# Eight cores, a decoder layer with two attention branches and product-key experts: another order of the jobs up to the first residual, one order for each engine

## The chip, the cores and the metric

The kernel runs on the eight cores of one Trainium2 chip. A core has five engines, each with its own instruction queue that it works off in order: TensorE (PE, matmuls and the weight loads that go with them), VectorE (DVE), ScalarE (ACT), GpSimd (POOL) and SyncE (SP), which here only starts transfers. They meet through semaphores. Memory on the core is SBUF (128 partitions) and PSUM (eight banks, where matmuls write). The metric is the device time of the slowest core, in microseconds.

## What is computed

One layer over 256 tokens of width 1024. Everything up to `x1` is what the change is about:

```python
h = _rmsnorm(x, attn_norm)
proj = h @ w_in                       # 3360 columns: q_a, kv_a (6 x 128), gate_a, qkv_b (3 x 512), z_b, a_b, b_b
o_a = _nsa(...)                       # compressed, selected and window attention, gated and summed
o_b = _gdn(qkv_b, z_b, a_b, b_b, ...) # short convolution (4 taps), silu, gated delta rule
x1  = x + concatenate([o_a, o_b]) @ w_out
x2  = x1 + _peer(_rmsnorm(x1, ffn_norm), ...)  # 8 heads, top 16 of 128 x 128 keys, gather u and v rows
```

In `_gdn` a unit lower triangular matrix `m = A + I` has to be inverted for every head and block of tokens. In `_nsa` the compressed branch takes blocks of 32 tokens of k and v, adds a position table and sends them through a two-layer network (`cmp_w1`, gelu, `cmp_w2`).

## The kernel before

Each core ends up with 32 of the 256 tokens. It computes for itself all keys and values of the tokens up to its own (its tokens are always placed last in the 256), then attention and the delta rule for its 32 tokens, then x1, then the experts for its 32 tokens. The cores don't talk to each other.

The work until x1 and the routing behind it is a list of *jobs*. A job is one bank's worth of matmuls on TensorE, named by a tuple such as `("w32", 1)`. `job_list()` writes the list out by hand (line 147 on). Job number n uses PSUM bank n mod 8. TensorE runs the jobs in the order of the list: `begin` waits until the bank's last user has been evicted, `end` raises `ps_full`. VectorE, ScalarE and GpSimd each have a function `run(job)` with their share of a job (eviction, norms, exponentials), and they walk the same list (`TAKEN`, the list with its second and third job exchanged). All operations of VectorE and ScalarE for a job thus stand at that job's place in the queue.

The jobs that the change moves:

- `k`, `v`, `v1`: projections of the delta rule's keys and values, weights GK (four blocks of 256 columns, 1 MB each). `k` and `v` are pairs of 128 columns in one bank (32 matmul records in the trace, two per fp32 matmul); `v 0` is the pair of the first two value heads, `v1` the third and fourth head alone (16 records each, line 599). On VectorE each is followed by its short convolution (`conv`, lines 1082 and 1084), on ScalarE by its Silu.
- `kx`, `kvv`: keys and values of the selected and window branch, weights in one 2 MB load (`KVW[0]`), 16 records for each half of the tokens (line 615). `kv1` is the projection of the compressed branch's k and v and of the gates.
- `own` (line 621, 64 records, 4.2 MB): queries, gates and z of the own tokens. `gq` (line 628, 32 records, 2 MB): queries of the delta rule; `gqt` transposes them, and VectorE and ScalarE then run their convolution and Silu.
- `kvct`: transposes k and v for the compressed branch; `windows()` on VectorE (four operations, line 1187) lays out the blocks, `h1` (line 775, 64 records, both halves of W1, 2 MB each) and `h1t`, `c2k`, `c2v` are the two-layer network; `kct`, `sc`, `pct`, `oc` attend to it.
- `kk`, `kc`, `kq`: products of keys with keys and queries. `w32 n`, `p32 n` (n = 1 to 4, 64 records of 32x32 each, lines 681 and 688), `w5`, `p5` (lines 696, 705, 706), `w6`, `p6` (lines 713, 720) are the steps of the inversion: each needs the eviction of the one before. This is the chain of the delta rule, and it goes on with `r1` (line 729), `x`, `r0`, `og`.
- `kt`, `vtok`, `qt`, `s`, `pt`, `o`: transposes, scores, softmax and value products of attention. Between each two steps of the chain `job_list()` places such jobs as *fill*, so that TensorE has work while VectorE evicts the step.
- `ot`, `y` (line 836): output projection; `h2t` ends x1. After it come `q`, `qyt`, `sk` and the routing.

SyncE issues all weight loads into one SBUF buffer `W` (lines 402 to 434). The first list of 16.2 MB goes out without a wait; the later loads reuse parts of `W` and wait for the job that reads the old contents: W1[0] after `k 1`, W1[1] after `kvv 1`, WOUT (4.2 MB) after `own`, WQ[1] (4.2 MB) after `h1`, WQ[0] after `v1 1`.

Of the kernel before, what the change touches and what calls it, by code (L numbers as in the profile page):

```python
# [178 lines left out]
TAKEN = [JOBS[0], JOBS[2], JOBS[1], *JOBS[3:]]  # L179
# [15 lines left out]
def build(nc, dram, out_d):  # L195
    ctx = ExitStack()
    with ctx:
        def sem(name):
            return ctx.enter_context(nc.semaphore(name))
# [5 lines left out]
        GK = [W[:, A0 + i * DC * 256:A0 + (i + 1) * DC * 256].rearrange("p (c n) -> p c n", c=DC) for i in range(4)]  # L205
        W1 = [W[:, at:at + 4096].rearrange("p (m n) -> p m n", m=16) for at in (A0, C0)]
        OWNWT = W[:, B0:C0].rearrange("p (c j n) -> p c j n", c=DC, j=JJ)
        WOUT = W[:, B0:B0 + DC * D].rearrange("p (c n) -> p c n", c=DC)
        KVW = [W[:, C0:G0].rearrange("p (c n) -> p c n", c=DC), W[:, E0:W_COLS].rearrange("p (c n) -> p c n", c=DC)]
        GQW = W[:, G0:E0].rearrange("p (c n) -> p c n", c=DC)  # L210
        WQ = [W[:, lo:lo + DC * D].rearrange("p (c n) -> p c n", c=DC) for lo in (A0, C0)]
# [69 lines left out]
        SM = [take(S, CV_AT + 4 * S + u * S) for u in range(4)]  # L281
# [10 lines left out]
        SQQ = take(GH * OWN, QP_AT + 4 * QPW).rearrange("p (h t) -> p h t", h=GH)  # L292
        HG = KR[:, 0].rearrange("p h d -> p (h d)")[:, 0:2 * 2 * 2 * NC16].rearrange("p (c k n) -> p c k n", c=2, k=2)
        GQT, HS = (take(256, TMP2_AT + i * 256) for i in range(2))
# [59 lines left out]
        xt_in, kv_in, w1_in, wq_in = ([sem(f"{n}_in{i}") for i in range(2)] for n in ("xt", "kv", "w1", "wq"))  # L354
# [45 lines left out]
        def _(sp):  # L400
# [16 lines left out]
            sp.dma_start(OWNWT.rearrange("p c j n -> p (c j n)"), dram["own"]).then_inc(load_in["own"], 16)
            sp.dma_start(flat(GQW), dram["gq"]).then_inc(load_in["gq"], 16)
# [6 lines left out]
            full(sp, "kvv", 1)  # L425
            sp.dma_start(flat(W1[1]), dram["w1"][1]).then_inc(w1_in[1], 16)

# [119 lines left out]
        def _(pe):  # L547
# [28 lines left out]
            def run(job):  # L576
# [19 lines left out]
                elif kind == "v1":  # L596
                    pe.wait_ge(gk_in[3], 16)
                    for c in range(DC):
                        last = mm(b[:, 0:S], GK[3][:, c, T * P:(T + 1) * P], HT[:, c], start=c == 0, stop=c == DC - 1)  # L599
                    end(last)  # L600
                elif kind in ("k", "v"):
                    n = a[0] + (2 if kind == "v" else 0)
                    pe.wait_ge(gk_in[n], 16)
                    pe.wait_ge(s["ht_ready"], DC)
                    for i in range(2):
                        for c in range(DC):
                            last = mm(b[:, i * S:(i + 1) * S], GK[n][:, c, i * P:(i + 1) * P], HT[:, c], start=c == 0, stop=c == DC - 1)  # L607
                    end(last)
                elif kind in ("kx", "kvv", "kv1"):
                    n = int(kind == "kv1")  # L610
                    pe.wait_ge(kv_in[n], 16)
                    pe.wait_ge(s["ht_ready"], DC)
                    lo, hi = {"kx": (0, 256), "kvv": (256, 512), "kv1": (0, KV1W)}[kind]
                    for c in range(DC):
                        last = mm(b[:, 0:hi - lo], HT[:, c, T * P:(T + 1) * P], KVW[n][:, c, lo:hi], start=c == 0, stop=c == DC - 1)  # L615
# [288 lines left out]
        def _(act):  # L904
# [18 lines left out]
            def run(job):  # L923
                kind, *a = job
                T = a[-1] if a else 0
                b = bank(*job)
# [49 lines left out]
                elif kind == "v1":  # L976
                    act.wait_ge(s["conv_ready"], 4 + T)
                    A(CV[:, 6 + T], CV[:, 6 + T], ACT.Silu).then_inc(s["silu_ready"], 1)
                elif kind in ("k", "v"):
                    if job != ("k", 0):  # L980
                        silu(a[0] + (2 if kind == "v" else 0))
# [5 lines left out]
                elif kind in ("kc", "w5", "w6", "r0", "kvct", "pt", "kt", "qt", "pct", "h2t", "ot", "qyt", "q", "gq", "h1"):  # L987
                    full(act, *job)
                    if kind == "gq":

                        act.wait_ge(s["kr_ready"], NT)
# [53 lines left out]
            for job in TAKEN:  # L1045
# [17 lines left out]
        def _(dve):  # L1063
# [127 lines left out]
            def run(job):  # L1191
                kind, *a = job
                T = a[-1] if a else 0
                b = bank(*job)
# [26 lines left out]
                elif kind == "v1":  # L1221
                    full(dve, *job)
                    qp = QP[:, 6 + T:7 + T]
                    release(v.tensor_tensor(qp[:, 0, CONV_K - 1:CONV_K - 1 + S], b[:, 0:S], RSTD, ALU.mult), *job)
                    evacuated(dve, *job)
                    conv(CV[:, 6 + T:7 + T], qp, [10 + T], S).then_inc(s["conv_ready"], 1)
                elif kind in ("k", "v"):
                    n = a[0] + (2 if kind == "v" else 0)
# [3 lines left out]
                    qp = QP[:, 2 * n:2 * n + 2]  # L1232
# [4 lines left out]
                    conv(CV[:, 2 * n:2 * n + 2], qp, [4 + 2 * n, 5 + 2 * n], S).then_inc(s["conv_ready"], 1)  # L1237
# [250 lines left out]
            for job in TAKEN:  # L1488
                run(job)
                if job in (("w32", 1), ("p32", 1)):  # L1490
                    rotate_keys(0 if job[0] == "w32" else 1)
                if job == ("p32", 2):
                    windows()
# [28 lines left out]
def prepare(inputs):  # L1522
# [27 lines left out]
    def put(name, a):  # L1550
# [17 lines left out]
        "kv0": rows(np.concatenate([kvcols(2), kvcols(4), kvcols(3), kvcols(5)], 1)),  # L1568
# [31 lines left out]
```

## Time and profile before

| | |
|---|---|
| runs, all cores | 283.24, 268.39, 267.69 us, median 268.39 |
| profiled execution | 268.55 us |
| its spans | 266.7 (core 0), 265.2, 259.1, 265.7, 261.9, 263.1, 261.4, 263.8 |
| busy on core 0 | PE 187.6 us (70%), DVE 128.1, POOL 76.9, ACT 43.1 |
| the chain that ended last | PE 40%, POOL 13%, issue 12%, DVE 11% |

The span of a core runs from its first to its last instruction. Busy times are shares of the whole span, the part behind x1 with its gathers included. "Issue" is time in which an engine waited for nothing that the profile shows. Line numbers (L621) are those of the kernel before. The granted clock is the share of 2.4 GHz at which TensorE was allowed to run; it is 1.0 or 0.5 nearly everywhere.

### The profile page before, as it was taken

Reading aid. Unit: us, or ns where it says so; the run is one execution under the profiler, and the core shown is the slowest. Engines: PE = TensorE matmul, PEld = TensorE weight load, DVE = VectorE, ACT = ScalarE, POOL = GpSimd, SP = SyncE. Lnnn points to the kernel's source line nnn. Section 1 sums busy time; section 2 is a strip of 40 time slices with the busy share of each in tenths; the row PEclk is TensorE's granted clock in tenths of the full one; section 3 lists DMA queues with packets and bytes.
Section 4 is the critical chain, followed back from the end, with each engine's and each line's share of the span. In section 5 each row is a group of like instructions: output and inputs, shape, how many; then the busy total and the mean of one; then the engine's idle time right before and its main releaser. Section 6 shows DMA issues by size and latency. Waiting matters only on the chain.

```text
span 266.7 us, 4607 instructions; the slowest of 8 cores (259.1 to 266.7 us)
## 1 busy us (share of the span) xinstructions
PE 187.6 (70%) x1857; PEld 120.1 (45%) x1857; DVE 128.1 (48%) x409; ACT 43.1 (16%) x100; POOL 76.9 (29%) x93
## 2 busy tenths in 40 slices
PE   8899999996966994899897100000598649965863
PEld 8689989873734682798464100000111001222520
DVE  1403867965590745623218783100499679900000
ACT  3435152230010076310012100200000000000000
POOL 3000002210100022000007077775177747745000
PEclk9999999999895997555699855555555555579979
DMA  7999999978594089980000169999999999999971
GB/s 191 333 349 343 328 354 323 334 251 315 167 305 167 2 267 318 332 349 2 0 2 9 25 197 274 324 336 345 317 336 318 332 338 314 340 323 329 315 271 51
DMA packets 13124, 67.51 MB, mean 253 GB/s; under 512 B 1584, under 2 KB 2608, under 8 KB 11440
## 3 DMA queue, kind: packets, MB, share of 16 engines
q0 software_dynamic: 9216, 33.56, 38.4%
q1 hardware_dynamic: 3888, 33.67, 38.0%
q8 instruction: 14, 0.23, 0.3%
q14 instruction: 6, 0.05, 0.1%
HBM read 66.90 MB, written 0.13 MB: 251 GB/s over the span
## 4 chain that ended last, share of the span: by engine, by line
PE 40%; POOL 13%; issue 12%; DVE 11%; another core or an unknown queue 10%; DMA 10%; ACT 3%; POOLq 0%; SPq 0%; DVEq 0%
POOL W L543 13%; PE PS L615 8%; PE PS L607 8%; DMA W<-in_v,E 7%; PE PS L599 3%; DMA E<-in_xt 2%; PE PS L836 2%; PE PS L621 2%; DVE E L1119 2%; PE PS L564 2%; DVE E L1084 1%; PE PS L854 1%; PE PS L628 1%; PE PS L820 1%
## 5 line engine op out<-in xcount | busy, mean ns | idle before, releaser
L890 PE MATMUL PS<-E 96*128 96x512 bf16 x64 | 32.5, 621 | 27.3 <-DVE E L1475 19.0
L1513 DVE SCALAR_TENSOR_TENSOR E<-W,PS 128x1024 f32<-128x1024 f32 x32 | 37.0, 1215 | 5.6 <-issue 4.3
L543 POOL DMA_INDIRECT W<-in_u,E x32 | 30.2, 945 | 22.5 <-issue 8.9
L543 POOL DMA_INDIRECT W<-in_v,E x32 | 30.0, 936 | 15.5 <-issue 12.4
L899 PE MATMUL PS<-W,E 128*32 128x256 f32 x256 | 23.4, 451 | 10.2 <-issue 5.1
L890 PEld LDWEIGHTS PS<-E 96*128 96x128 bf16 x64 | 4.6, 113 | 54.4 <-issue 42.5
L460 POOL TENSOR_TENSOR E<-E,MHALF 128x1 f32<-128x1 f32 (+4 forms) x8 | 6.6, 826 | 56.6 <-DVE E L1343 22.1
L615 PE MATMUL PS<-W,E 128*128 128x256 f32 (+1 forms) x96 | 22.1, 385 | 0.0
L607 PE MATMUL PS<-E,W 128*128 128x256 f32 x96 | 21.2, 379 | 0.0
L899 PEld LDWEIGHTS PS<-W,E 128*32 128x32 f32 x256 | 10.3, 124 | 23.7 <-issue 23.0
L615 PEld LDWEIGHTS PS<-W,E 128*128 128x128 f32 x96 | 17.9, 190 | 2.8 <-DMA W<-in_kv 0.3
L607 PEld LDWEIGHTS PS<-E,W 128*128 128x128 f32 x96 | 18.1, 190 | 2.4
L873 PE MATMUL PS<-C,E 128*32 128x16 f32 x64 | 1.7, 218 | 21.2 <-DVE E L1152 12.5
L1519 DVE TENSOR_TENSOR E<-X,PS 128x256 f32<-128x256 f32 x1 | 0.4, 421 | 30.6 <-PE PS L899 30.6
L479 POOL TENSOR_TENSOR E<-E,PR 128x256 f32<-128x256 f32 x2 | 1.4, 724 | 45.8 <-DVE E L1351 45.8
L1084 DVE SCALAR_TENSOR_TENSOR E<-E,PR 128x256 f32<-128x256 f32 (+1 forms) x36 | 13.1, 405 | 0.6
L1007 ACT ACTIVATE E<-PS 128x256 f32<-128x256 f32 (+5 forms) x23 | 8.4, 393 | 28.8 <-PE PS L564 20.0
L873 PEld LDWEIGHTS PS<-C,E 128*32 128x32 f32 x64 | 1.3, 148 | 21.6 <-issue 21.6
L1060 ACT ACTIVATE E<-E 128x8 f32<-128x8 f32 x4 | 0.8, 209 | 61.8 <-DVE E L1513 43.4
L1475 DVE COPY E<-PS 128x16 f32<-128x16 f32 x2 | 0.3, 175 | 19.9 <-remote 19.3
L564 PE MATMUL PS<-C,E 128*128 128x128 f32 (+2 forms) x39 | 7.8, 320 | 2.6 <-DVE E L1387 1.7
L599 PE MATMUL PS<-E,W 128*128 128x256 f32 x32 | 9.4, 458 | 0.0
(261 smaller groups left out, 280.1 us busy)
## 6 DMA issues: line engine op xcount, KB each, us to landing
W<-in_wq SPq DMA_DIRECT2D x2, 4096.0 KB, 22.6
W<-in_own SPq DMA_DIRECT2D x1, 4192.0 KB, 39.2
W<-in_gk SPq DMA_DIRECT2D x4, 1024.0 KB, 16.9
W<-in_w SPq DMA_DIRECT2D x2, 2048.0 KB, 16.3
W<-in_wout SPq DMA_DIRECT2D x1, 4096.0 KB, 18.0
W<-in_kv SPq DMA_DIRECT2D x1, 2048.0 KB, 23.8
W<-in_gq SPq DMA_DIRECT2D x1, 2048.0 KB, 44.6
W<-in_kv SPq DMA_DIRECT2D x1, 1056.0 KB, 8.6
```

Source lines behind the costliest of these rows:

```text
L460: g.tensor_tensor(a, a, half, ALU.pow).then_inc(signal, 1)
L543: g.indirect_dma_start(ring(n), None, dram["u" if n < OWN else "v"], bass.IndirectOffsetOnAxis(EROW[:, t:t + 1], 0)).then_inc(row_in[n % R ...
L564: last = nc.tensor.transpose(b[0:n, at:at + parts], a, IDENT[0:parts, 0:parts])
L599: last = mm(b[:, 0:S], GK[3][:, c, T * P:(T + 1) * P], HT[:, c], start=c == 0, stop=c == DC - 1)
L607: last = mm(b[:, i * S:(i + 1) * S], GK[n][:, c, i * P:(i + 1) * P], HT[:, c], start=c == 0, stop=c == DC - 1)
L615: last = mm(b[:, 0:hi - lo], HT[:, c, T * P:(T + 1) * P], KVW[n][:, c, lo:hi], start=c == 0, stop=c == DC - 1)
L621: last = mm(b[rows(j), 0:OWNW], HT[:, c, OWN0:S], OWNWT[:, c, j], start=c == 0, stop=c == DC - 1)
L890: last = mm(PS[:, k + i, :], SELX[0:PARTS * OWN, n % PAIRS], HB[0:PARTS * OWN, i * 512:(i + 1) * 512], start=True, stop=True)
L899: last = mm(PS[rows(j), 2 * BSLOTS, 0:YW], COEFZ[:, t], ring(n)[:, j * YW:(j + 1) * YW], start=t == 0, stop=t == OWN - 1)
L1007: release(A(dst, src, ACT.Copy), *job)
L1084: ins = v.scalar_tensor_tensor(out[:, i], src[:, i, j:j + n], w[:, k, j:j + 1], out[:, i], ALU.mult, ALU.add)
L1513: v.scalar_tensor_tensor(JUNK[t % 2], ring(t), 1.0, PS[:, k:k + 2, :].rearrange("p k n -> p (k n)"), ALU.mult, ALU.mult, accum_out=DOTS[:, ...
```

## The change

The list of jobs gets another order until x1, and each of VectorE and ScalarE its own order, made from the list by moves.

- `own` and `gq` go ahead of `v 0`, and so in front of the chain's first step; `kvct` comes before `gb`, both `kx` stand together. `v` is now four jobs of 128 columns, and `v1` is gone. Behind the chain's steps stand, in order, v 1 / h1 / v 2 / gqt, h1t, kt 0 / v 3 / c2k, c2v, qt, kc / kt 1, kq, lq / kvv 0 / s 0, s 1, vtok 0 / s 2, s 3, kct, vtok 1 / pt 0, pt 1, sc / kvv 1 / pt 2, pt 3, pct / o 0, o 1 / o 2, o 3, oc. `vtok` now takes two heads for both halves of the tokens in place of four heads for one half.
- New items that only VectorE or ScalarE have: `conv n`, `silu n`, `rotate n`, `windows`. They stand behind evictions that the chain waits for.
- The weights lie in `W` in another order, `KVW[0]` is split in two loads of 1 MB (`kx`, `kvv`). SyncE's first list is now xt, kv1, consts, gk 0, params, gk 1, kx, consts, gq, local, own, gk 2, kvv, gk 3, the same bytes. Then: W1[0] after `k 1` as before, W1[1] after `kx 1`, WOUT after `own`, WQ[0] after `h1`, and WQ[1] in four pieces of 1 MB after `h1`, `v 1`, `v 3` and `kvv 1`.

```diff
-    jobs = [("ssq",), ("kv1", 0), ("rcol",), ("kv1", 1), ("k", 0), ("gcol",), ("gb", 0), ("gb", 1), ("k", 1), ("kx", 0), ("kvv", 0),
-            ("kk", 0), ("kk", 1), ("v", 0), ("kvct", 0), ("kvct", 1), ("kx", 1)]
+    jobs = [("ssq",), ("kv1", 0), ("rcol",), ("kv1", 1), ("k", 0), ("gcol",), ("kvct", 0), ("kvct", 1), ("gb", 0), ("gb", 1), ("k", 1),
+            ("kx", 0), ("kx", 1), ("kk", 0), ("kk", 1), ("gq",), ("own",), ("v", 0)]
 
     for step, fill in (
-            ([("w32", 1)], [("kvv", 1)]),
-            ([("p32", 1)], [("own",)]),
-            ([("w32", 2)], [("v1", 0)]),
-            ([("p32", 2)], [("gq",)]),
-            ([("w32", 3)], [("v1", 1)]),
-            ([("p32", 3)], [("qt",), ("gqt", 0), ("gqt", 1), ("h1",)]),
-            ([("w32", 4)], [("kt", 0), ("kt", 1), ("vtok", 0), ("vtok", 1)]),
-            ([("p32", 4)], [("h1t",), ("kc",), ("kq",), ("lq",)]),
-            ([("w5",)], [("s", 0), ("s", 1), ("c2k",), ("c2v",)]),
-            ([("p5",)], [("s", 2), ("s", 3), ("kct",)]),
+            ([("w32", 1)], [("v", 1)]),
+            ([("p32", 1)], [("h1",)]),
+            ([("w32", 2)], [("v", 2)]),
+            ([("p32", 2)], [("gqt", 0), ("gqt", 1), ("h1t",), ("kt", 0)]),
+            ([("w32", 3)], [("v", 3)]),
+            ([("p32", 3)], [("c2k",), ("c2v",), ("qt",), ("kc",)]),
+            ([("w32", 4)], [("kt", 1), ("kq",), ("lq",)]),
+            ([("p32", 4)], [("kvv", 0)]),
+            ([("w5",)], [("s", 0), ("s", 1), ("vtok", 0)]),
+            ([("p5",)], [("s", 2), ("s", 3), ("kct",), ("vtok", 1)]),
             ([("w6",)], [("pt", 0), ("pt", 1), ("sc",)]),
-            ([("p6",)], [("pt", 2), ("pt", 3)]),
-            ([("r1",)], [("o", 0), ("o", 1)]),
-            ([("x",)], [("o", 2), ("o", 3), ("pct",)]),
-            ([("r0",)], [("oc",)]),
+            ([("p6",)], [("kvv", 1)]),
+            ([("r1",)], [("pt", 2), ("pt", 3), ("pct",)]),
+            ([("x",)], [("o", 0), ("o", 1)]),
+            ([("r0",)], [("o", 2), ("o", 3), ("oc",)]),
             ([("og",)], [("ot", 0), ("y", 0)])):
...
+def reordered(*moves):
+
+    order = [JOBS[0], JOBS[2], JOBS[1], *JOBS[3:]]
+    for after, *items in moves:
+        order = [j for j in order if j not in items]
+        at = order.index(after) + 1
+        order[at:at] = items
+    return order
+
+
+DVE_ORDER = reordered(
+    (("gb", 1), ("windows",)),
+    (("w32", 1), ("conv", 0)),
+    (("p32", 1), ("conv", 1), ("rotate", 0)),
+    (("v", 2), ("p32", 2), ("conv", 2)),
+    (("w32", 3), ("gqt", 0), ("gqt", 1)),
+    (("p32", 3), ("rotate", 1)),
+    (("w32", 4), ("c2k",), ("c2v",)),
+    (("p32", 4), ("conv", 3)))
+ACT_ORDER = reordered(
+    (("own",), ("silu", 0), ("silu", 1)),
+    (("h1t",), ("silu", 2), ("gqt", 1), ("kt", 0)),
+    (("kvv", 0), ("silu", 3)),
+    (("w5",), ("p5",), ("s", 0), ("s", 1), ("w6",), ("vtok", 0), ("s", 2), ("s", 3)))
...
             full(sp, "k", 1)
             sp.dma_start(flat(W1[0]), dram["w1"][0]).then_inc(w1_in[0], 16)
...
-            full(sp, "kvv", 1)
+            full(sp, "kx", 1)
             sp.dma_start(flat(W1[1]), dram["w1"][1]).then_inc(w1_in[1], 16)
-
             full(sp, "own")
             sp.dma_start(flat(WOUT), dram["wout"]).then_inc(load_in["wout"], 16)
 
             full(sp, "h1")
-            sp.dma_start(flat(WQ[1]), dram["wq"][1]).then_inc(wq_in[1], 16)
-            full(sp, "v1", 1)
             sp.dma_start(flat(WQ[0]), dram["wq"][0]).then_inc(wq_in[0], 16)
+            for n, reader in enumerate((("h1",), ("v", 1), ("v", 3), ("kvv", 1))):
+                full(sp, *reader)
+                at = slice(n * 2 * D, (n + 1) * 2 * D)
+                sp.dma_start(flat(WQ[1])[:, at], dram["wq"][1][:, at]).then_inc(wq_in[1], 16)
```

## Rows read from the trace of the kernel before

**Rows 1.** Spans and mean granted clock of the cores, two of eight.

```profile
core 0: 266.7 us, clock 0.763
core 1: 265.2 us, clock 0.753
```

**Rows 2.** The page's 40 slices of core 0 (6.67 us each): clock, DMA rate.

```profile
PEclk9999999999895997555699855555555555579979
...
GB/s 191 333 349 343 328 354 323 334 251 315 167 305 167 2 267 318 332 349 2 0 2 9 25 197 274 324 336 345 317 336 318 332 338 314 340 323 329 315 271 51
```

**Rows 3.** Busy time by stretches, core 0: from:to, length, busy (records), clock, DMA.

```profile
0.00:54.90 54.90, 53.03 (x278) 46.67 (x278) 29.66 (x99) 18.84 (x33) 5.90 (x12) 1.00 0.97 319
54.90:65.30 10.40, 7.98 (x191) 5.71 (x191) 6.63 (x19) 2.44 (x5) 1.73 (x2) 1.00 0.81 290
65.30:82.50 17.20, 12.20 (x254) 8.08 (x253) 9.66 (x23) 1.17 (x3) 0.70 (x1) 0.81 0.81 248
82.50:103.00 20.50, 18.00 (x372) 13.95 (x372) 10.05 (x37) 8.58 (x23) 2.58 (x6) 0.91 0.43 145
103.00:127.10 24.10, 21.10 (x156) 18.68 (x156) 10.93 (x46) 5.92 (x20) 0.54 (x1) 0.51 0.69 239
```

**Rows 4.** Timeline of TensorE, core 0: start, duration, line, records, [idle before <- releaser].

```profile
65.35 2.34 PE L621 MATMUL PS<-W,E 128*32 128x262 f32 x18 [2.06 <-issue]
...
72.57 0.75 PE L688 MATMUL PS<-E 32*32 32x32 f32 x64
...
82.57 0.31 PE L681 MATMUL PS<-E 32*32 32x32 f32 x4 [5.02 <-issue]
82.81 5.43 PE L599 MATMUL PS<-E,W 128*128 128x256 f32 x16
...
95.27 0.74 PE L688 MATMUL PS<-E 32*32 32x32 f32 x64
...
103.04 0.21 PE L705 MATMUL PS<-E 32*32 32x32 f32 x2 [1.94 <-issue]
...
107.86 1.94 PE L713 MATMUL PS<-E 64*64 64x64 f32 x16 [0.77 <-DVE E L1310]
...
113.06 1.11 PE L564 MATMUL PS<-C,E 128*128 128x128 f32 x4
114.02 1.89 PE L729 MATMUL PS<-E 128*128 128x32 f32 x8
...
127.14 3.64 PE L836 MATMUL PS<-W,E 128*32 128x256 f32 x32 [0.46 <-ACT E L1007]
...
132.21 1.93 PE L836 MATMUL PS<-W,E 128*32 128x256 f32 x32 [0.46 <-ACT E L1007]
```

**Rows 5.** Timeline of TensorE, core 1.

```profile
62.99 3.74 PE L621 MATMUL PS<-W,E 128*32 128x262 f32 x64
...
67.34 3.72 PE L599 MATMUL PS<-E,W 128*128 128x256 f32 x16
71.16 0.80 PE L688 MATMUL PS<-E 32*32 32x32 f32 x64
...
79.32 0.25 PE L681 MATMUL PS<-E 32*32 32x32 f32 x4 [3.13 <-issue]
...
98.62 0.21 PE L705 MATMUL PS<-E 32*32 32x32 f32 x2 [0.87 <-issue]
```

**Rows 6.** Timeline of SyncE, core 0: when a load was issued.

```profile
36.56 0.49 SPq L424 DMA_DIRECT2D SUBK<-in_subk  x1
```

**Rows 7.** The page: packets of the instruction queue; KB and us to landing.

```profile
q8 instruction: 14, 0.23, 0.3%
...
SUBK<-in_subk SPq DMA_DIRECT2D x1, 128.0 KB, 23.6
```

**Rows 8.** VectorE, core 0: the windows' group on the page's lines; kk's last operation.

```profile
L1187 DVE TENSOR_TENSOR E<-E,PR 64x480 f32<-64x480 f32 x4 | 3.8, 945 | 0.1
...
51.76 0.31 DVE L1292 STREAM_TRANSPOSE E<-E 128x128 f32<-128x128 f32 x1
```

More of the change, by code:

```diff
@@ L204, in build, with part @@
         W = sb("W", W_COLS)
-        GK = [W[:, A0 + i * DC * 256:A0 + (i + 1) * DC * 256].rearrange("p (c n) -> p c n", c=DC) for i in range(4)]
-        W1 = [W[:, at:at + 4096].rearrange("p (m n) -> p m n", m=16) for at in (A0, C0)]
+        def part(at, n):
+            return W[:, at:at + DC * n].rearrange("p (c n) -> p c n", c=DC)
+        GK = [part(at, 256) for at in (0, DC * 256, V0, V0 + DC * 256)]
+        GQW = part(Q0, GW)
+        W1 = [W[:, at:at + 4096].rearrange("p (m n) -> p m n", m=16) for at in (0, C0)]
         OWNWT = W[:, B0:C0].rearrange("p (c j n) -> p c j n", c=DC, j=JJ)
[L208 to L211, printed above, removed]
+        WOUT = part(B0, D)
+        KVW = {"kv1": part(C0, KV1W), "kx": part(K0, 256), "kvv": part(V0 + DC * 512, 256)}
+        WQ = [part(at, D) for at in (0, K0)]
         C, L, PR = sb("C", NCONST), sb("L", NLOCAL), sb("PR", NPARAM)
@@ L280, in build @@
         RT1, NR1, D0, RT0 = (take(GH * OWN, DL_AT + GW + i * GH * OWN).rearrange("p (h t) -> p h t", h=GH) for i in range(4))
-        SM = [take(S, CV_AT + 4 * S + u * S) for u in range(4)]
+        SM = [take(S, NT * 4 * 2 * DH + u * S) for u in range(4)]
         PT = [take(S, PT_AT + u * S).rearrange("p (k n) -> p k n", k=NT) for u in range(4)]
@@ L291, in build @@
         QC, EG, QD, DU = (take(GH * OWN).rearrange("p (h t) -> p h t", h=GH) for _ in range(4))
-        SQQ = take(GH * OWN, QP_AT + 4 * QPW).rearrange("p (h t) -> p h t", h=GH)
-        HG = KR[:, 0].rearrange("p h d -> p (h d)")[:, 0:2 * 2 * 2 * NC16].rearrange("p (c k n) -> p c k n", c=2, k=2)
-        GQT, HS = (take(256, TMP2_AT + i * 256) for i in range(2))
+        SQQ = take(GH * OWN, SQX_AT + 1408).rearrange("p (h t) -> p h t", h=GH)
+        GQT, HS = take(256, SQX_AT + 768), take(256, SQX_AT + 1024)
+        HG = take(2 * 2 * 2 * NC16, SQX_AT + 1280).rearrange("p (c k n) -> p c k n", c=2, k=2)
         KC, KC2, KC3, KC4 = take(DH), take(2 * DH), take(DH), take(DH)
@@ L353, in build @@
         load_in = {n: sem(f"{n}_in") for n in loads}
-        xt_in, kv_in, w1_in, wq_in = ([sem(f"{n}_in{i}") for i in range(2)] for n in ("xt", "kv", "w1", "wq"))
+        xt_in, w1_in, wq_in = ([sem(f"{n}_in{i}") for i in range(2)] for n in ("xt", "w1", "wq"))
+        kv_in = {n: sem(f"{n}_in") for n in ("kv1", "kx", "kvv")}
         gk_in = [sem(f"gk_in{i}") for i in range(4)]
@@ L595, in run @@
                     end(last)
-                elif kind == "v1":
-                    pe.wait_ge(gk_in[3], 16)
+                elif kind == "v":
+                    pe.wait_ge(gk_in[2 + T // 2], 16)
                     for c in range(DC):
-                        last = mm(b[:, 0:S], GK[3][:, c, T * P:(T + 1) * P], HT[:, c], start=c == 0, stop=c == DC - 1)
+                        last = mm(b[:, 0:S], GK[2 + T // 2][:, c, T % 2 * P:(T % 2 + 1) * P], HT[:, c], start=c == 0, stop=c == DC - 1)
                     end(last)
-                elif kind in ("k", "v"):
-                    n = a[0] + (2 if kind == "v" else 0)
-                    pe.wait_ge(gk_in[n], 16)
+                elif kind == "k":
+                    pe.wait_ge(gk_in[T], 16)
                     pe.wait_ge(s["ht_ready"], DC)
@@ L670, in run @@
                 elif kind == "vtok":
-                    pe.wait_ge(s["silu_ready"], 5)
-                    transposes(b, [CV[:, 4 + h, T * P:(T + 1) * P] for h in range(GH)])
+                    pe.wait_ge(s["silu_ready"], 4 + 2 * T)
+                    transposes(b, [CV[:, 4 + 2 * T + i, t * P:(t + 1) * P] for i in range(2) for t in range(NT)])
                 elif kind == "w32":
@@ L749, in run @@
                     pe.wait_ge(s["rt_ready"], 1)
-                    for t in range(NT):
-                        evacuated(pe, "vtok", t)
+                    for i in range(2):
+                        evacuated(pe, "vtok", i)
                     for h in range(GH):
@@ L848, in run @@
                     evacuated(pe, "h2t")
-                    for i in (1, 0):
-                        pe.wait_ge(wq_in[i], 16)
+                    pe.wait_ge(wq_in[0], 16)
+                    pe.wait_ge(wq_in[1], 64)
                     for c in range(DC):
@@ L925, in run @@
                 T = a[-1] if a else 0
-                b = bank(*job)
+                b = bank(*job) if job in JOB else None
                 if kind == "ssq":
@@ L975, in run @@
                     A(RT1, b[:, 0:GH * OWN].rearrange("p (h t) -> p h t", h=GH), ACT.Copy).then_inc(s["rt_ready"], 1)
[L976 to L981, printed above, removed]
+                elif kind == "silu":
+                    act.wait_ge(s["conv_ready"], 3 + T)
+                    A(CV[:, 4 + T], CV[:, 4 + T], ACT.Silu).then_inc(s["silu_ready"], 1)
+                elif kind == "k" and T == 1:
+                    silu(1)
                 elif kind == "gqt" and T == 1:
@@ L1023, in run @@
                     act.wait_ge(s["vscale_ready"], 1)
-                    for h in range(GH):
-                        ins = A(VB[:, T, h], b[:, h * P:(h + 1) * P], ACT.Copy, scale=vscale[:, T, h:h + 1])
+                    for n in range(4):
+                        h, t = 2 * T + n // 2, n % 2
+                        ins = A(VB[:, t, h], b[:, n * P:(n + 1) * P], ACT.Copy, scale=vscale[:, t, h:h + 1])
                     release(ins, *job)
@@ L1044, in run @@
                     A(PC, PC, ACT.Exp, scale=DH ** -0.5).then_inc(s["pc_ready"], 1)
-            for job in TAKEN:
+            for job in ACT_ORDER:
                 run(job)
@@ L1193, in run @@
                 T = a[-1] if a else 0
-                b = bank(*job)
+                b = bank(*job) if job in JOB else None
                 if kind == "ssq":
@@ L1220, in run @@
                     v.reciprocal(BETA, BETA).then_inc(s["beta_ready"], 1)
-                elif kind == "v1":
+                elif kind == "v":
                     full(dve, *job)
-                    qp = QP[:, 6 + T:7 + T]
+                    qp = QP[:, 4 + T:5 + T]
                     release(v.tensor_tensor(qp[:, 0, CONV_K - 1:CONV_K - 1 + S], b[:, 0:S], RSTD, ALU.mult), *job)
[L1225 to L1228, printed above, removed]
+                elif kind == "conv":
+                    evacuated(dve, "v", T)
+                    conv(CV[:, 4 + T:5 + T], QP[:, 4 + T:5 + T], [8 + T], S).then_inc(s["conv_ready"], 1)
+                elif kind == "rotate":
+                    rotate_keys(T)
+                elif kind == "windows":
+                    windows()
+                elif kind == "k":
                     full(dve, *job)
@@ L1487, in _ @@
                 v.tensor_scalar(HT[:, c], XT[:, c], XG[:, c:c + 1], None, ALU.mult).then_inc(s["ht_ready"], 1)
-            for job in TAKEN:
+            for job in DVE_ORDER:
                 run(job)
[L1490 to L1493, printed above, removed]
             def coefficients(i):
@@ L1567, in prepare @@
         "gk": np.stack([rows(w_in[:, qkv0 + GW + n * 256:qkv0 + GW + (n + 1) * 256]) for n in range(4)]),
[L1568 removed]
+        "kx": rows(np.concatenate([kvcols(2), kvcols(4)], 1)), "kvv": rows(np.concatenate([kvcols(3), kvcols(5)], 1)),
         "kv1": rows(np.concatenate([kvcols(0), kvcols(1), w_in[:, a0 + GH:a0 + 2 * GH], w_in[:, a0:a0 + GH]], 1)),
```

39 lines of the change are left out of this document (19 added, 20 removed).

## Prediction

> **What bounds the kernel now.** I began with the spans of the cores [rows 1]: core 0 ends last with 266.7 us, core 1 is 1.5 us behind it, so the second one counts too. The 40 slices [rows 2] say where to look: TensorE is granted its full 2.4 GHz until about 66 us, falls to 1.2 GHz for a while around 83 us and again from 103 to 130 us; the DMA moves over 300 GB/s for the first 60 us and again from 100 to 113. The change touches nothing behind the residual x1, which ends with the matmuls at 132.21 [rows 4] and leaves some 130 us of expert routing and row gathers; the question is when x1 is done.
>
> The table by stretches of core 0 [rows 3] shows an engine that is full until 54.9 us (53.0 busy) and then loses time: 2.4 us idle in the next 10.4, 5.0 in 17.2, 2.5 in 20.5. The timeline of TensorE names the idle time: 2.06, 5.02 and 1.94 us "issue", nothing the profile shows is waited for [rows 4]. Two things identify it. By the counts in [rows 3] the stalls come after 278+191 = 469, then 254 and then 372 matmul records; core 1 stalls at the same two later places, in the same helper runs after 60 and 5 records [rows 5]. And the instruction queue moves 14 packets with 0.23 MB, 16.4 KB each [rows 7]: two times 1857 instructions over about 15 blocks is near 250 instructions, or 125 matmuls with their weight loads, a block. 254 and 372 are two and three blocks. So TensorE stands because its next block of instructions isn't there. I estimate how long a block takes to come from the start of the block before it: the 595th record lies in the middle of the run at 72.57, and the following block is there at 82.57, 9.7 us later; on core 1 71.5 to 79.32, 7.8 us; the last one, from inside the run at 95.27 to 103.04, 7.6 us [rows 4, 5]. In all three cases a 4 MB transfer was under way. A block of wide projections lasts far longer than that, a block of 32x32 matmuls (64 records in 0.75 us) doesn't.
>
> The Trainium skill (Runtime: NRT & Kernel Launch, Instruction fetch mechanics) says that instructions come in 16 KiB blocks, the next fetched while the current one runs, and that crossing into one is mostly hidden. The block size agrees with the trace; "mostly hidden" does not beside 5.02 us, and if it held, rival 1 below would be the forecast.
>
> **The change, stretch by stretch, for TensorE.** No matmul is added or removed, so its work is only moved.
>
> Until w32 1: own (3.7 us) and gq (as many columns, so 3.7) come ahead of it; kvv 0 and half of v 0 (16 records each, 3.7 as v1 on core 1) go behind it; kvct only moves forward inside the stretch [rows 5]. The sum is 0 to 0.5 us; I take +0.4, w32 1 at 55.4 on core 0. The weights are there in time: own now ends 13.0 MB into the queue, at 319 GB/s 41 us, and is wanted at 48 (55.4 less v 0 and itself); the whole first list, 16.2 MB, takes 51 [rows 3]. On VectorE the windows (four operations, 3.8 us) and kx 1 now stand before kk; the last kk operation ended at 52.07 [rows 8], so it has 3.3 us until 55.4. Cost between 0 and 1 us; I take 0, since VectorE also has gaps ahead of kk.
>
> From w32 1 to the end of h1: w32 1, v 1, p32 1 are 0.7 + 3.7 + 0.7 us, so TensorE reaches h1 at about 60.5. But h1 needs both w1 halves. The second is queued earlier now (after kx 1), yet it still stands behind everything else. The small SUBK load ahead of it, issued at 36.56, lands 23.6 us later, at 60.2 [rows 6, 7]; 2.1 MB more at the 330 GB/s of [rows 2] make 6.4 us: it lands at 66.6. TensorE thus idles 6 us, on every core alike, which is a new wait in place of old ones. What is late next is everything behind h1 on its queue. After an idle of 5.02 us the wide projection at 82.81 took 5.43 us, against 3.72 on core 1 at full clock [rows 4, 5]; so I give h1 5.4 and not 3.7: it ends at 72.0. The wout load is now issued after own at about 52 us and queued behind w1, wq follows, and the DMA has no pause until about 98 us (66.6 plus 2.5 loads of 4.2 MB, 12.7 us each).
>
> From h1 to the block boundary in p5 (record 1094 in both orders, since at w32 1's start the new order has 342 records, then 64 each for a w32, p32 and h1): the work left is six 32x32 runs at 0.7 (4.1 us), v 2, v 3 and kvv 0 at 3.6 (10.8) and the small jobs. Those I take from the fourth row of [rows 3]: 18.0 us busy, less v 1 (5.7), three 32x32 runs (2.1), h1 (3.7 at own's price) and vtok 1 (0.4), is 6.1. Together 21 us, ending at 93.0 if nothing holds. But the stretch crosses blocks at records 595, 722, 846, 970 and 1094, with 4.4 to 6 us of work in each, and the DMA is loaded throughout. Block time by the nearest rows: 7.6 to 9.7 us with 4 MB transfers running, under 7.5 where core 0 didn't stall at its end (65.35 to 72.9) [rows 4]. wq 1 is now cut in four pieces of 1 MB, so the later blocks should come sooner; I take 7.0. The first boundary, 595, is in w32 2 at 72.5; four blocks at 7.0 give 100.5. A drop of the clock in these stalls makes v 2, v 3 and kvv 0 up to 1.7 us longer each, but mostly fills the stalls.
> So the boundary in p5 is passed at 100.5 on all cores, against 103.04 on core 0 and 98.62 on core 1 [rows 4, 5]: -2.5 and +1.9 us. Waits of VectorE and ScalarE lie inside: c2k's chain, the q convolution and the value convolutions with their Silus now stand behind evictions that the chain needs, and the wide job beside each step covers them.
>
> From there to x1: kvv 1 (16 records) is new here, between p6 and r1. Before the change TensorE is at 1.2 GHz from 103 to 130 us [rows 2]. Its price is between 3.5 us at full clock and 6.9 at half (twice that); I take the 5.4 of the nearest row, the projection at 82.81 [rows 4]. pt 2 and pt 3 (1.1 us, at 113.06) leave the place before r1: -1.1; they go where o 0 and o 1 stood, and those one step on. w6's eviction stands before two softmax exponentials on ScalarE: -0.5. vtok 1 (1.1 us) falls in the wait for p5's eviction (TensorE stood until 107.86), which stays: 0. That is +3.8. The other side: the projection at 82.81 brought the clock back, and it then held through small jobs until about 103 us [rows 2, 4]. If kvv 1 does the same, r1 to og, 13.1 us between 114.02 and 127.14, take about 9.0 (matmuls halve, evictions don't), and y 0 takes 1.9 like the one at 132.21 instead of 3.64, with 0.4 less in the warm-up matmuls: -6.2. Together -2.4. Ends: +5.3 (6.9 - 1.1 - 0.5, clock not regained) and -7 (the clock never lost: kvv 1 another 1.9 shorter, w6 and p6 1.0 each, the transposes 0.7).
>
> **The sum.** Core 0: 266.7 - 2.5 - 2.4 = 261.8. Core 1: 265.2 + 1.9 - 2.4 = 264.7, and it is the slower of the two. The profiled execution took 268.55 for a span of 266.7, 1.85 more, and the median of the runs is 0.16 lower: 264.7 + 1.85 - 0.16 = 266.4 us.
>
> **Rivals.**
> 1. Faster: the blocks come in time. For it: core 0 passed two blocks without a stall between 82.57 and 103.04, and the small pieces of wq. Against: that was with the DMA idle from 84 to 93 [rows 2]. Then the boundary is passed at 93.0: core 1 gets 265.2 - 5.6 - 2.4 = 257.2, or 258.9 us; with a clock that is never lost 254. Chance 0.33, for anything under 263.
> 2. Slower: kvv 1 stands in the serial tail at half clock and doesn't bring it back. For it: matmuls with N=32 left TensorE at a mean clock of 0.51 from 103 to 127 us though it was busy for 21.1 of 24.1 us [rows 3]. The price is +5.3 instead of -2.4; on core 1 265.2 + 1.9 + 5.3 = 272.4, or 274.1 us. It decides if r1 still takes 1.9 us. Against: the recovery after 82.81. Chance 0.17.
> 3. The change brings nothing: the stalls only change places, core 1 gains in the tail what it loses before, 268.4. Chance 0.12, the same side as the forecast.
>
> **How the numbers follow.** The forecast has 0.38, rival 3 0.12: within 2% (263.0 to 273.8, about what a measurement of this kernel can tell) 0.50, faster 0.33, slower 0.17. The range reaches to rival 1 with some clock lost and to rival 2: 257 to 273.5. The forecast's own is 263 to 270.
>
> **What would show it.** h1 waiting for a DMA into W until about 66.6 us, 5 to 6 us of idle TensorE ahead of it; "issue" gaps of 1 to 3 us inside w32 3, p32 3 and p32 4 at the same records on all cores; the p5 boundary at 100.5; kvv 1 taking about 5.4 us and r1 after it about 1.0. I am wrong if w1 lands before 62, if the gaps are absent, or if r1 takes 1.9.

## The result, and the profile after

The changed kernel takes 276.87 us (median of 4 runs, 276.35 to 279.69) against 268.6 for the kernel before in the same series: 1.034 times as long, 95% interval 1.025 to 1.043. The chip has a slower state, so ratios and intervals are taken over the fast runs (they are not quotients of the medians), and so is the time of the last experiment. I had forecast 266.4. The profiled execution took 276.35 us for a longest span of 274.0, on core 6.

The spans, to be set beside [rows 1]:

```profile
core 0: 269.8 us, clock 0.751
core 1: 273.6 us, clock 0.728
...
core 6: 274.0 us, clock 0.757
```

The 40 slices of core 6, beside [rows 2]: the clock (six falls to 0.7 or less in place of three, the long one behind x1 among them), the DMA rate.

```profile
PEclk9999999998695959568699855555555555577979
...
GB/s 160 332 337 345 354 333 322 341 317 344 328 337 342 304 243 2 0 0 155 0 2 6 24 163 278 334 337 312 336 339 322 314 342 322 321 342 343 320 169 33
```

In these slices the DMA stays over 300 GB/s until 96 us, and it stops at about 101. Before, it paused from 87 to 93 and ran at 167 to 251 around 57, 70 and 83 us.

By stretches, core 6, with the columns of [rows 3]: until w32 1; until h1 ends; until the code block boundary in p5 (the start of a new 16 KB block of TensorE's instructions); until r1; until x1.

```profile
0.00:57.10 57.10, 54.17 (x342) 44.59 (x342) 32.43 (x103) 20.46 (x37) 7.69 (x14) 1.00 0.95 315
57.10:74.30 17.20, 11.13 (x209) 7.32 (x208) 8.56 (x26) 0.83 (x2) 0.70 (x1) 0.80 1.03 336
74.30:107.20 32.90, 27.61 (x548) 22.39 (x547) 15.79 (x56) 7.67 (x16) 3.39 (x7) 0.79 0.78 264
107.20:122.90 15.70, 12.33 (x102) 10.22 (x92) 6.18 (x23) 7.10 (x23) 0.00 (x0) 0.67 0.00 1
122.90:140.80 17.90, 16.58 (x154) 12.70 (x152) 6.39 (x25) 2.65 (x10) 0.55 (x1) 0.81 0.19 59
```

The timeline of TensorE on core 6, beside [rows 4, 5]. L713 and L720 are w32 and p32 (L681 and L688 before), L633 is v (L599), L647 kvv (L615), L807 h1 (L775), L745 w6, L761 r1, L868 y.

```profile
57.16 0.75 PE L713 MATMUL PS<-E 32*32 32x32 f32 x64
57.84 3.72 PE L633 MATMUL PS<-E,W 128*128 128x256 f32 x16
...
63.57 0.33 PE L720 MATMUL PS<-E 32*32 32x32 f32 x17 [1.47 <-issue]
68.50 5.90 PE L807 MATMUL PS<-W,E 128*32 128x256 f32 x64 [4.60 <-DMA W<-in_w]
...
75.78 0.37 PE L713 MATMUL PS<-E 32*32 32x32 f32 x18 [0.85 <-issue]
76.08 3.72 PE L633 MATMUL PS<-E,W 128*128 128x256 f32 x16
...
83.80 0.86 PE L713 MATMUL PS<-E 32*32 32x32 f32 x48 [1.93 <-issue]
84.59 6.46 PE L633 MATMUL PS<-E,W 128*128 128x256 f32 x16
90.98 0.75 PE L720 MATMUL PS<-E 32*32 32x32 f32 x64
...
98.36 0.75 PE L720 MATMUL PS<-E 32*32 32x32 f32 x40 [2.19 <-issue]
99.04 6.06 PE L647 MATMUL PS<-W,E 128*128 128x256 f32 x16
...
111.47 1.94 PE L745 MATMUL PS<-E 64*64 64x64 f32 x16 [2.30 <-issue]
...
117.89 5.18 PE L647 MATMUL PS<-W,E 128*128 128x256 f32 x16
122.91 0.97 PE L761 MATMUL PS<-E 128*128 128x32 f32 x8
...
132.90 2.71 PE L868 MATMUL PS<-W,E 128*32 128x256 f32 x32 [0.46 <-ACT E L1035]
```

h1 waits 4.60 us for w1. Four issue gaps (1.47, 0.85, 1.93 and 2.19 us) lie on the block raster of [rows 3], one every 125 or so records. The 2.30 us ahead of w6 do not: they stand at the same record on every core (2.27 to 2.30 us) and stay when the loads are held back, so they are no late code, and what they are is open. Three wide projections run at about half clock (6.46, 6.06 and 5.18 us in place of 3.72).

Averages over the eight cores say more than one core. I take from each core's timeline the start of w32 1, the end of h1 (only where its place is the same), the 1095th matmul record (the block boundary in p5), r1, the first y, and the square of x1 on ScalarE behind h2t, called x1 here. In us:

| kernel | w32 1 | h1 ends | p5 boundary | r1 | y 0 | x1 | span |
|---|---|---|---|---|---|---|---|
| before | 56.3 | | 99.1 | 110.6 | 123.7 | 132.6 | 263.4 |
| after | 57.0 | 73.8 | 106.1 | 121.4 | 131.4 | 139.7 | 271.6 |
| difference | +0.7 | | +7.0 | +10.8 | +7.7 | +7.0 | +8.2 |

The time is lost between w32 1 and the boundary in p5 (6.3 of 7.0 us until x1). Behind it the stretch up to r1, with kvv 1 in it, is 3.8 us longer, and the one behind r1, with the better clock, is 3.8 us shorter. The part after x1, which the change doesn't touch, took 1.2 us more in this execution.

### The profile page after: what moved, and what is told of

Same layout as the page of the kernel before. It is cut to its first block, busy times and chain, and to the rows that moved or that the text cites. A ratio compares the mean times of both kernels' runs of the same rounds, so it can differ in the third digit from the quotient of the medians.

```text
span 274.0 us, 4610 instructions; the slowest of 8 cores (269.2 to 274.0 us)
## 1 busy us (share of the span) xinstructions
PE 191.4 (70%) x1857; PEld 120.3 (44%) x1857; DVE 128.1 (47%) x410; ACT 44.3 (16%) x102; POOL 77.8 (28%) x93
## 4 chain that ended last, share of the span: by engine, by line
PE 36%; DMA 20%; POOL 13%; issue 11%; another core or an unknown queue 10%; DVE 8%; ACT 1%; POOLq 0%; SPq 0%; DVEq 0%; ACTq 0%
POOL W L577 12%; PE PS L647 9%; DMA W<-in_w 9%; DMA W<-in_v,E 8%; PE PS L640 5%; DMA W<-in_kv 4%; PE PS L633 4%; PE PS L807 2%; PE PS L868 2%; PE PS L598 2%; DVE E L1148 2%; PE PS L886 1%; PE PS L852 1%; PE PS L720 1%
## 5 line engine op out<-in xcount | busy, mean ns | idle before, releaser
L922 PE MATMUL PS<-E 96*128 96x512 bf16 x64 | 32.5, 621 | 28.5 <-DVE E L1508 20.1
L931 PE MATMUL PS<-W,E 128*32 128x256 f32 x256 | 25.7, 489 | 9.9 <-DMA W<-in_v,E 5.3
L647 PE MATMUL PS<-W,E 128*128 128x256 f32 (+1 forms) x96 | 26.0, 433 | 0.4 <-DMA W<-in_kv 0.4
L647 PEld LDWEIGHTS PS<-W,E 128*128 128x128 f32 x96 | 20.7, 219 | 4.5 <-DMA W<-in_kv 0.8
L931 PEld LDWEIGHTS PS<-W,E 128*32 128x32 f32 x256 | 11.0, 130 | 24.9 <-issue 23.0
L633 PE MATMUL PS<-E,W 128*128 128x256 f32 x64 | 17.6, 437 | 0.0
L633 PEld LDWEIGHTS PS<-E,W 128*128 128x128 f32 x64 | 13.8, 221 | 2.8 <-issue 0.4
L640 PE MATMUL PS<-E,W 128*128 128x256 f32 x64 | 14.1, 379 | 0.0
L640 PEld LDWEIGHTS PS<-E,W 128*128 128x128 f32 x64 | 12.1, 190 | 1.6
```

Source lines behind the costliest of these rows:

```text
L633: last = mm(b[:, 0:S], GK[2 + T // 2][:, c, T % 2 * P:(T % 2 + 1) * P], HT[:, c], start=c == 0, stop=c == DC - 1)
L640: last = mm(b[:, i * S:(i + 1) * S], GK[T][:, c, i * P:(i + 1) * P], HT[:, c], start=c == 0, stop=c == DC - 1)
L647: last = mm(b[:, 0:n], HT[:, c, T * P:(T + 1) * P], KVW[kind][:, c], start=c == 0, stop=c == DC - 1)
L922: last = mm(PS[:, k + i, :], SELX[0:PARTS * OWN, n % PAIRS], HB[0:PARTS * OWN, i * 512:(i + 1) * 512], start=True, stop=True)
L931: last = mm(PS[rows(j), 2 * BSLOTS, 0:YW], COEFZ[:, t], ring(n)[:, j * YW:(j + 1) * YW], start=t == 0, stop=t == OWN - 1)
```

## The experiments

The theories: **A**, the code blocks of TensorE come late because the weight loads use the same DMA, and the change keeps these loads running through the stretch where TensorE eats code fastest. **B**, the clock lost in h1's wait explains the slow part behind it, without any load. **C**, the wait for w1 itself is the lost time. The expectations name them so.

**Loads held back.** Nothing is moved on TensorE, only the moment at which SyncE issues wout and wq:

```diff
-            full(sp, "own")
+            full(sp, "p32", 4)
             sp.dma_start(flat(WOUT), dram["wout"]).then_inc(load_in["wout"], 16)
-
-            full(sp, "h1")
             sp.dma_start(flat(WQ[0]), dram["wq"][0]).then_inc(wq_in[0], 16)
```

> The changed kernel, with the wout and wq loads held back until p32 4 is done, so that nothing but code is loaded between w1's landing at 67 to 69 us and p32 4. Theory A (code blocks come late because the weight loads share the DMA): the issue gaps of 0.9, 1.9 and 2.2 us in w32 2, w32 3 and p32 4 go, the clock isn't lost there, v 3 and kvv 0 take 3.7 us and not 6; the boundary in p5 moves from 107 to about 97 us and the time from 276.9 to about 268. Rival B (the wait for w1 alone costs the clock, and the gaps and slow projections behind it would be there without any load): gaps and the 6 us projections stay, boundary at 105 to 107, time 276 to 278.

269.59 us, 1.0025 (0.9991 to 1.0059) times the kernel before: the whole loss of the change is gone. The boundary in p5 comes at 99.0 us (mean of the cores), 7.1 earlier. TensorE's timeline, core 4 (L631 v, L645 kvv, L711 w32, L718 p32, L805 h1):

```profile
68.92 6.03 PE L805 MATMUL PS<-W,E 128*32 128x256 f32 x64 [5.26 <-DMA W<-in_w]
74.88 0.75 PE L711 MATMUL PS<-E 32*32 32x32 f32 x64
75.56 3.72 PE L631 MATMUL PS<-E,W 128*128 128x256 f32 x16
...
80.97 0.75 PE L711 MATMUL PS<-E 32*32 32x32 f32 x64
81.65 3.72 PE L631 MATMUL PS<-E,W 128*128 128x256 f32 x16
...
92.39 6.31 PE L645 MATMUL PS<-W,E 128*128 128x256 f32 x16 [0.71 <-DVE E L1422]
```

The wait for w1 and the slow h1 are still there, but the runs at 74.88 and 80.97 are whole (64 records, no gap) and v 3 takes 3.72 us. A holds, and B falls as the cause of the gaps. kvv 0 stays slow (about 6.3 us) on five of the cores without any issue gap: before it come 7 us of small jobs with 0.90 and 0.71 us waits for VectorE. On cores 1, 6 and 7 it takes 3.72 us behind the same jobs and waits, and there the boundary comes at 96.2 to 97.7, as expected; the other five have it at 99.2 to 101.0. What decides between the two is open.

The trace has the packets of the instruction queue too, with their start, and they show the mechanism directly. In the changed kernel all 32 issue gaps over 0.4 us at a block boundary end 2.2 to 2.8 us after such a packet starts. The packet takes about as long with loads running (0.9 to 1.7 us) as with the loads held (0.9 to 1.4); it is its start that differs. Over the four blocks behind h1, on the mean of the cores, it comes 4.4 us after the block before it was entered in the changed kernel, and 1.2 us after it here. Code is late because its packet starts late. What holds the packet back inside the DMA the trace doesn't show.

**TensorE kept busy while h1 waits.** `warm(b, 12)` ahead of h1's waits.

> The changed kernel, with 12 matmuls on ONES in h1's own bank ahead of its wait for w1, so that TensorE works through most of the 4.6 us wait. If the clock lost in that wait is what costs (rival B), h1 takes 3.7 us and not 5.9 and much of what follows runs at full clock: boundary in p5 at about 101, time 271. If code blocks set the pace behind h1 (theory A), only the 2.2 us of h1 come back and are partly lost again at the next block: 275 to 276.5.

274.19 us, 1.020 (1.015 to 1.026). h1 takes 3.66 us on cores 2, 3, 4 and 6, so it was the clock that stretched it there; on the others a wait of 2.3 to 4.7 us is left and it takes 5.0 to 6.0. It still ends at 74.1 us on the mean, as the added matmuls delay its start (69.5 instead of 68.0). The gaps behind it hardly shrink: between w32 1 and the boundary they sum to 6.2 us on the mean of the cores, against 7.2 (core 3, L814 c2, L720 p32):

```profile
68.52 3.66 PE L808 MATMUL PS<-W,E 128*32 128x256 f32 x64 [2.56 <-DMA W<-in_w]
...
80.36 0.63 PE L814 MATMUL PS<-C,E 128*128 128x64 f32 x4 [2.88 <-issue]
...
95.40 1.08 PE L720 MATMUL PS<-E 32*32 32x32 f32 x64 [2.92 <-issue]
96.40 6.31 PE L647 MATMUL PS<-W,E 128*128 128x256 f32 x16
```

The boundary moved by 2.0 us to 104.1 (1.7 at the same job), and boundary and time both lie between what A and B said: this run alone doesn't settle it. The warm-up also adds 24 records, and so the gaps stand at other jobs (c2, where they were in w32 3): they follow the count of instructions, not the job.

**h1 later.** Fill behind p32 1, w32 2, w32 3 is v 2, v 3, h1:

```diff
-            ([("p32", 1)], [("h1",)]),
-            ([("w32", 2)], [("v", 2)]),
+            ([("p32", 1)], [("v", 2)]),
+            ([("w32", 2)], [("v", 3)]),
...
-            ([("w32", 3)], [("v", 3)]),
+            ([("w32", 3)], [("h1",)]),
```

> The changed kernel, with v 2, v 3, h1 as fill behind p32 1, w32 2, w32 3 (h1 was behind p32 1), c2k and c2v one step later. The wait for w1 is gone, since h1 comes after 75 us. If that wait is simply lost time (theory C): the boundary in p5 is 5 to 7 us earlier, 100, and the time 270. If code blocks set the pace anyway (theory A), the time saved goes into longer issue gaps at the same records: boundary at 103 to 105, time 273 to 275.

274.82 us, 1.021 (1.013 to 1.029); boundary at 102.7. The wait for w1 is gone, and most of what it cost has gone into code (core 1, L806 h1, L719 p32):

```profile
78.17 5.93 PE L806 MATMUL PS<-W,E 128*32 128x256 f32 x60 [4.61 <-issue]
...
93.58 0.76 PE L719 MATMUL PS<-E 32*32 32x32 f32 x40 [3.90 <-issue]
```

The issue gaps between record 342 and 1100 sum to 9.4 us on the mean of the cores, against 7.2 in the changed kernel and 5.4 in the one before. Alone this repair brings 2 us of the 5 that TensorE stood there.

**One order for all engines.** Jobs and loads of the changed kernel, each conv, silu and rotate at its job's own place.

> The changed kernel's jobs and loads, with VectorE and ScalarE in the list's own order: each conv, silu and rotate stands where its job stands, as before the change; only the windows keep their new place, since h1 needs them. If the own orders do their work (evictions of the chain's steps not behind convolutions), TensorE waits for evictions here and the time rises by 2 to 5 us over 276.9. If the waits of TensorE are for w1, code and its clock, the eviction orders are hidden and the time stays within 1 us.

280.87 us, 1.045 (1.038 to 1.053), 4.0 us above the changed kernel. The separate orders are worth that within this order of jobs. TensorE now waits for evictions of the chain, as on core 1 (L709 w32):

```profile
82.80 0.33 PE L709 MATMUL PS<-E 32*32 32x32 f32 x16 [1.08 <-DVE E L1325]
...
92.96 0.74 PE L709 MATMUL PS<-E 32*32 32x32 f32 x64 [0.49 <-DVE E L1325]
```

**The kernel before, with its loads held back.** wout after v1 1, wq after p5, no job moved.

> The kernel before the change with its wout load issued after v1 1 (was after own) and its wq loads after p5 (were after h1 and v1 1); no job is moved. Theory A (code blocks are late because of the weight loads): the issue gaps of 5.0 and 1.9 us on core 0 (2.2 to 3.1 and 0.9 to 1.4 on the others) go, v1 1 takes 3.7 and not 5.4, the boundary in p5 comes at about 93 instead of 99 (mean of the cores), the time is about 263. Rival (the gaps belong to the place in the code, not to the loads): they stay, and the time stays at 268 to 269.

267.86 us, 0.995 (0.990 to 1.001): same, where I expected 263. The gap in w32 3 (5.0 us on core 0, 2.2 to 3.1 on the others) is gone on all cores, but wout, issued at 80 us, now runs until about 95, and the block that begins in p32 4 is late on six cores, by 1.5 to 4.9 us. On core 1, the slowest:

```profile
89.74 0.58 PE L687 MATMUL PS<-E 32*32 32x32 f32 x44 [2.25 <-issue]
```

The boundary comes at 96.0 (99.1 before). I had counted only the two gaps that were visible and not the blocks that the later load would hit. The mean of the eight spans fell by 3 us (260 against 263 in the runs of the series) and the time by 1: it is the slowest core that counts, and the late block hits the cores unequally (boundary from 92.4 to 101.2).

**Both repairs.** h1 late and the loads held until p32 4.

> The changed kernel with both repairs: h1 behind w32 3 and the wout and wq loads held until p32 4. Alone, holding the loads brought the boundary in p5 from 106.1 to 99.0 us and h1 late from 106.1 to 102.7. If the wait for w1 is lost time once the code blocks are in time (C and A together): no gap over 1 us between w32 1 and p32 4, boundary at 91 to 93, time 262. If not, it stays near the 269.6 of the loads held alone.

261.06 us, 0.969 (0.959 to 0.979) of the kernel before, and 5.7% under the changed kernel (261.06/276.87). It is the fastest. Core 4 (L630 v, L644 kvv, L804 h1, L717 p32):

```profile
65.31 0.33 PE L717 MATMUL PS<-E 32*32 32x32 f32 x17 [1.63 <-issue]
...
75.63 3.66 PE L804 MATMUL PS<-W,E 128*32 128x256 f32 x64
...
85.36 3.72 PE L644 MATMUL PS<-W,E 128*128 128x256 f32 x16
...
91.69 0.22 PE L734 MATMUL PS<-E 32*32 32x32 f32 x2 [0.67 <-issue]
...
127.20 3.66 PE L883 MATMUL PS<-W,E 128*32 128x256 f32 x64 [1.56 <-DMA W<-in_wq]
```

The boundary is at 90.6, 15.5 us before the changed kernel, where the single repairs brought 7.1 and 3.4: with only one of them the other holds TensorE. One gap over 1 us at a block boundary is left (in p32 1, while w1 is loading; 0.4 to 2.1 us on the cores), against my "none". The 0.67 us ahead of p5 are off the raster, nearly alike on all cores (0.67 to 0.74), and no late code. The last row is the price of holding the loads: q waits 1.6 to 2.5 us for wq on three cores. The page's slices show the DMA idle from about 72 to 85 us and the clock full until about 91:

```profile
PEclk9999999999999985877998555555555555897977
...
GB/s 147 233 327 336 363 322 323 326 357 314 159 5 4 174 323 315 318 301 349 166 6 23 134 253 323 379 294 321 327 348 311 331 343 338 318 347 311 311 166 41
```

**kvv 1 out of the tail.**

```diff
-            ([("w32", 4)], [("kt", 1), ("kq",), ("lq",), ("c2k",), ("c2v",)]),
-            ([("p32", 4)], [("kvv", 0)]),
+            ([("w32", 4)], [("kt", 1), ("kq",), ("lq",), ("c2k",), ("c2v",), ("kvv", 0)]),
+            ([("p32", 4)], [("kvv", 1)]),
...
-            ([("p6",)], [("kvv", 1)]),
+            ([("p6",)], [("pt", 2), ("pt", 3)]),
```

> As the one before, with kvv 1 taken out of the tail: kvv 0 behind w32 4, kvv 1 behind p32 4, and behind p6, r1, x, r0 the fill of the kernel before the change. This prices the step of the prediction on the tail. If kvv 1 in the tail costs as much as it gives back in clock (5.2 us for kvv 1 against 3.7 at full clock, and 3.7 us less from r1 to x1, as measured): 2 us slower than the one before, with r1 at 1.9 us and r1 to y 0 at 13 us. If the clock regained there was worth nothing, it is 1.5 to 4 us faster.

264.08 us, 0.979 (0.968 to 0.989), 3.0 us slower than with kvv 1 between p6 and r1. The boundary comes 2.1 us later (92.7), r1 2.1 us earlier (104.7 against 106.8), y 0 1.5 us later (117.8 against 116.3): r1 to y 0 takes 13.1 us, as before the change, instead of 9.4. On core 4 r1 is at half clock:

```profile
104.90 1.89 PE L758 MATMUL PS<-E 128*128 128x32 f32 x8 [0.21 <-issue]
```

In this order the wide projection in the tail pays for itself.

**The loads released 7 us earlier**, after h1 instead of p32 4.

> The fastest so far (h1 late, loads held until p32 4, 261.1 us) with the wout and wq loads released some 7 us earlier, after h1 at 78 us. It asks where the loads hurt. Theory A: two code blocks (the one reached in p32 4 and the one reached in p5) are now fetched beside the 4 MB loads: a gap of 1 to 4 us comes back in p32 4, kvv 0 takes over 5 us, the boundary in p5 moves from 90.6 to 94 or 96 and the time to 264 to 266, although q's wait of 1.6 us for wq on three cores goes. If the loads only mattered earlier (around w32 2 to p32 3), it is the same or 0.5 us faster: 260.5 to 261.

266.56 us, 0.992 (0.989 to 0.996), 5.5 us slower than with the later release; I had expected 264 to 266. The boundary comes at 95.5 against 90.6, on the mean of the cores. Core 4:

```profile
86.19 0.54 PE L717 MATMUL PS<-E 32*32 32x32 f32 x40 [3.37 <-issue]
86.67 5.41 PE L644 MATMUL PS<-W,E 128*128 128x256 f32 x16
```

The gap returned at the job that A named, on all eight cores (1.8 to 5.6 us), with a slow kvv 0 behind it (5.4 to 6.5 us), and nothing was changed but the moment at which wout and wq are issued. The packet with that block starts 4.0 to 7.2 us after the block before it was entered, against 1.0 to 1.4 us with the later release.

## Why the prediction was wrong

**What bounds the kernel** held. The stalls are code that isn't there: they follow the count of instructions when records are added, each ends 2.2 to 2.8 us after an instruction packet starts, they go when the loads are held and come back with them. The weighing of the Trainium skill (Runtime: NRT & Kernel Launch, Instruction fetch mechanics) also stands: the blocks of 16 KiB, the next one fetched while one runs, fit the packets of 16.4 KB, which start while the block before is at work; "mostly hidden" agrees only where the loads were held back (with both repairs the one boundary with a gap is that in p32 1, up to 2.05 us, beside w1); beside 4 MB loads the gaps of the changed job orders reached 5.56 us (the last experiment, core 6).

**Until w32 1**: +0.4 us forecast, +0.7 measured, mean of the cores.

**h1**: right in kind. It started at 68.0 (66.6 forecast), took 5.9 us (5.4), and ended at 73.8 (72.0), since w1 landed later than the sum of bytes at 330 GB/s made it. The wait itself was 4.7 us and not 6: TensorE reached h1 at 63.2 instead of 60.5, held up by w32 1's later start and by a late block in p32 1 (0.7 to 1.5 us on seven cores) that the forecast did not have. TensorE kept busy in the wait (h1 at 3.66 us on four cores) shows that the clock made h1 long.

**From h1 to the boundary in p5**: this is the step that failed. I wrote "I take 7.0", "four blocks at 7.0 give 100.5" and "A drop of the clock in these stalls ... mostly fills the stalls". Measured it was 106.1. From h1's end it took 32.3 us where I had 28.5. The first block began at 75.2 us and not at 72.5, and the four behind it took 7.7 us each on the mean of the cores and not 7.0. On core 6 the blocks begin at 75.8, 83.8, about 91.5, 98.4 and 107.2: 8.0, 7.7, 6.9 and 8.8 us. The first and the third ended in a gap, so the code set their length. The second and fourth did not: they hold v 3 at 6.46 and kvv 0 at 6.06, at a clock that had been lost. A stall can thus be paid twice, against my "mostly fills the stalls": v 3, slow on five cores, takes 3.72 us on all of them once the loads are held. For kvv 0 it is not shown, since it stays slow on five cores without any stall in code. The last block is also no case of fetching: it holds 7.1 us of work at full clock (84.89 to 91.98 on core 4 with both repairs), where I had 4.4 to 6 for each. My own rows allowed 9.7 and 7.6 to 7.8 us; the 7.0 lay under all three blocks that I had read as ended by a gap. The small pieces of wq, which I counted on, came behind a 4 MB wout and a 4 MB wq. Of the gaps that I named, the one in w32 3 came on seven cores, the one in p32 3 on four and the one in p32 4 on all eight.

**"On all cores"**: the cores did come together, at 106 and not at 100.5: the boundary lies between 103.9 and 107.3, before between 96.1 and 103.0. That is why the mean lost 7.0 us and core 0 only 2.3: it had been the unlucky core before.

**The tail**: -2.4 forecast, 0.0 measured from the boundary to x1 (33.6 us before and after). Up to r1 the sum of +3.8 is what was measured (11.5 to 15.3 us; kvv 1 5.18, forecast 5.4), with some luck in it: w6 starts 1.1 us earlier behind the boundary, where I had 0.5, and r1 4.9 us later behind w6, where I had 4.3. From r1 on I took 6.2 us for the regained clock and 3.8 came: 3.1 of 4.1 between r1 and y 0, 0.7 of 2.1 behind it, because the clock was lost again before y 0 or in it (2.65 to 3.64 us on the cores, where I had 1.9).

**Sum**: core 1 was forecast at 264.7 and took 273.6. Of the 8.9 us missed, 4.2 are the boundary (98.6 before, 104.7 after on this core: +6.1 where I had +1.9), 3.5 the tail up to x1 (34.0 before, 35.1 after: +1.1 where I had -2.4) and 1.2 the part after x1 (132.6 before, 133.8 after).

**The rivals**: none was the case. Rival 2 had the side but not the place: it needed r1 at 1.9 us, and r1 took 0.97; kvv 1 does bring the clock back, and moving it out showed that it is worth having there. Rival 1's premise, blocks in time behind an h1 that waits, is what the loads held back produced, and its price was wrong too: boundary at 99.0 where it had 93.0, and 269.59 us where it had 258.9, since the 21 us of work behind h1 took 24.9 with VectorE's waits and a slow kvv 0. Only with h1 late as well was the boundary at 90.6 and the time 261.06. Rival 3 has the stalls changing places, but core 1 gained nothing in the tail (+1.1). What I lacked was a slower case in which blocks take the 7.6 us and more of my own rows and the clock gives back less than the full sum.

## What to carry to other kernels

An unrolled kernel reads its code over the same DMA as its weights. Where TensorE runs many small matmuls, count its instructions, find the block boundaries, and keep large transfers out of the stretch before each: here the same job order took 276.9 or 269.6 us only by the moment at which 12.6 MB were issued. An earlier prefetch is not free even when the queue is idle and the buffer is ready. And before moving a job forward, add up the bytes queued ahead of its weights; of a kernel that took 276.9 us, moving h1 back and holding the loads were worth 2 and 7 us alone, and 16 together.

## What I had not expected of the hardware

A block fetched beside 4 MB loads came up to 5.6 us too late for a stretch that had about 5 us of work per block, though TensorE's code is only 0.23 MB in all and a block is there 2.2 to 2.8 us after its packet starts. The length of a stall did not say whether the clock is lost: after the same 1.93 us in w32 3, v 3 took 6.46 us on core 6, 5.00 on core 4 and 3.72 on core 0. And the gain of removing one of two waits in series was misleading both ways: h1 late alone looked nearly useless, because the code blocks took up its time.
